# Output weights loaded after the last prompt scores, output products spread over two banks, up-projection turned in banks of its own

### Which function is being tuned?

```python
q_nope, q_pe, ckv, kpe = mla_project(rmsnorm(x, g_mix), pos, w_in, g_q, g_kv, w_uq)

def mla_attend(q_nope, q_pe, q_pos, k_pos, ckv, kpe, w_uk, w_uv):
    q_lat = jnp.einsum('bqhn,chn->bqhc', q_nope, w_uk)
    s = jnp.einsum('bqhc,btc->bhqt', q_lat, ckv) + jnp.einsum('bqhr,btr->bhqt', q_pe, kpe)
    s = s.astype(jnp.float32) * ATTN_SCALE
    s = jnp.where((k_pos[None, :] <= q_pos[:, None])[None, None], s, -1e30)
    p = jax.nn.softmax(s, axis=-1).astype(ckv.dtype)
    o_lat = jnp.einsum('bhqt,btc->bqhc', p, ckv)
    return jnp.einsum('bqhc,chv->bqhv', o_lat, w_uv)

x = x + o.reshape(B, T, N_HEADS * V_HEAD) @ w_o
x = x + moe_swiglu(rmsnorm(x, g_ffn), ...)
```

### What was edited?

The load of `WO` waits for the last prompt scores (`s_mm`) instead of the last copy of prompt outputs (`s_oc`). The output products use banks 5 and 6 in turn instead of bank 6 alone, so a result waits for the copy of the one before the last; the 32 steps are dealt out as 2, 4 for each of b = 1 to 6, and 6, instead of 0, 4 each, and 8, and TensorE waits for `WO` in b = 0 instead of b = 1. The turns of the up-projection use banks 2, 3, 4 and 7, which no key uses, so they no longer wait for the keys' copies; VectorE copies them instead of ScalarE, and does this and its query copies ahead of the first turn of the cached latents. The query turns then wait for the last four of these copies bank by bank.

```diff
@@ SyncE's queue
-        sp.wait_ge(s_oc, H // 2)
+        sp.wait_ge(s_mm, NAU)
         sp.wait_ge(ql_ev, 5)
         sp.dma_start(WO[:, :, :], a["mla_w_o"][0].rearrange("(k p) n -> p k n", p=P)).then_inc(wukvo_in, 16)
@@ ScalarE
-        for h in range(H):
-            for c in range(2):
-                n = 2 * h + c
-                if n % 4 == 3:
-                    act.wait_ge(uk_t, n + 1)
-                    src = PS[0:NOPE, 2 + n // 4 % 4, :].rearrange("p (i x) -> p i x", i=2)
-                    nc.scalar.copy(UKT[:, h - 1:h + 1, :], src).then_inc(uk_ev, 4)
         for h in range(1, H, 2):
@@ VectorE
-        turn_latents(0)
+        for g in range(H // 2):
+            dve.wait_ge(uk_t, 4 * g + 4)
+            V_.tensor_copy(UKT[:, 2 * g:2 * g + 2, :], PS[0:NOPE, up_key_bank(g), :].rearrange("p (i x) -> p i x", i=2))\
+              .then_inc(uk_ev, 4)
         for h in range(0, H, 2):
             dve.wait_ge(qt_t, h + 1)
             V_.tensor_copy(QTR[:, h, :], PS[0:QH, h % 8, 0:T]).then_inc(qt_dve, 1)
+        turn_latents(0)
@@ TensorE
-        pe.wait_ge(k_ev, H)
         for n in range(2 * H):
             h, c = n // 2, n % 2
             if n % 4 == 0 and n >= 16:
                 pe.wait_ge(uk_ev, n - 12)
-            nc.tensor.transpose(PS[0:NOPE, 2 + n // 4 % 4, (n % 4) * P:(n % 4 + 1) * P],
+            nc.tensor.transpose(PS[0:NOPE, up_key_bank(n // 4), (n % 4) * P:(n % 4 + 1) * P],
                                 WUK[:, c, h * NOPE:(h + 1) * NOPE], ident).then_inc(uk_t, 1)
 
-        pe.wait_ge(uk_ev, 2 * H)
+        pe.wait_ge(k_ev, H)
         for h in range(H):
+            if h in UP_KEY_BANKS:
+                pe.wait_ge(uk_ev, 20 + 4 * UP_KEY_BANKS.index(h))
             if h >= 8:
@@ project_out
-            if k == 0 and 1 <= i < 4:
-                pe.wait_ge(x_mixed, i)
+            if k == 0 and 2 <= i < 4:
+                pe.wait_ge(x_mixed, i - 1)
@@ the running sequences
         for b in range(NB):
-            if b == 1:
-                pe.wait_ge(wukvo_in, 16 * 3)
             if 0 < b < NB - 1:
                 decode_scores(b + 1)
-            elif b:
-                fill(b, 4)
             pe.wait_ge(d_exp, 2 * b + 2)
...
             if b:
                 latent_turn(b - 1)
-                fill(b, 2)
+            else:
+                pe.wait_ge(wukvo_in, 16 * 3)
+            fill(b, 2)
...
             if b:
-                fill(b, 2)
+                fill(b, 2 if b < NB - 1 else 4)
             else:
                 decode_scores(1)
@@ the banks and the list
+UP_KEY_BANKS = (2, 3, 4, 7)
+
+def up_key_bank(g):
+
+    return UP_KEY_BANKS[g % 4]
+
-MIX_UNITS = [b for b in range(1, NB - 1) for _ in range(4)] + [NB - 1] * 8
+MIX_UNITS = [0] * 2 + [b for b in range(1, NB - 1) for _ in range(4)] + [NB - 1] * 6
@@ mix_bank
-    return 6 if i < 4 else i - 1
+    return 5 + i % 2 if i < 4 else i - 1
```

### What does the profiler show before the change?

The page is one execution under the profiler, slowest core; times in us unless marked ns, Lnnn a source line. Parts: engine busy times, 40 slices in busy tenths (PEclk is TensorE's granted clock), DMA queues, the critical chain, the costliest instruction groups (busy, mean ns, idle before and its releaser), DMA issues.

```text
span 1385.4 us, 20013 instructions
## 1 busy us (share of the span) xinstructions
PE 1333.9 (96%) x6806; PEld 1105.9 (80%) x6806; DVE 981.4 (71%) x932; ACT 797.3 (58%) x773; POOL 159.7 (12%) x249
## 2 busy tenths in 40 slices
PE   8799999999999899979999999999999999999996
PEld 6789898979767677468888888888888888888884
DVE  5533334355558585258888888888889888888885
ACT  4433333344545433036777777777777777777773
POOL 2344430001300000120001001010010010100100
PEclk8899999999979899989999999999999999999998
DMA  9688877312340764669999999999999999999981
GB/s 288 199 261 225 273 214 216 110 69 75 84 116 1 233 173 107 231 261 354 376 363 371 398 379 376 383 361 405 378 367 401 375 375 383 369 399 379 366 325 38
DMA packets 168662, 382.89 MB, mean 276 GB/s; under 512 B 45419, under 2 KB 82875, under 8 KB 166307
## 3 DMA queue, kind: packets, MB, share of 16 engines
q1 hardware_dynamic: 160907, 360.79, 72.9%
q0 software_dynamic: 7712, 21.53, 5.5%
HBM read 373.24 MB, written 27.03 MB: 289 GB/s over the span
## 4 chain that ended last, share of the span: by engine, by line
PE 92%; DVE 3%; ACT 1%; DMA 1%; issue 1%; POOL 0%; SPq 0%; DVEq 0%; ACTq 0%; POOLq 0%
PE PS L1746 25%; PE PS L1747 25%; PE PS L1748 25%; PE PS L2052 3%; PE PS L2098 2%; PE PS L2170 1%; PE PS L1957 1%; PE PS L1947 1%; PE PS L2006 1%; DMA LR<-rotary_gathered 1%; PE PS L1771 1%; PE PS L1985 1%; PE PS L2085 1%; PE PS L2124 1%; PE PS L1920 1%
## 5 line engine op out<-in xcount | busy, mean ns | idle before, releaser
L1168 DVE TENSOR_TENSOR LOW<-RAW,UH 128x2048 fp32r<-128x2048 f32 x275 | 628.1, 2292 | 139.2 <-ACT UH L794 139.1
L794 ACT CAST UH<-RAW 128x2048 fp32r<-128x2048 f32 x275 | 526.3, 1915 | 245.0 <-PE PS L1748 245.0
L1746 PE MATMUL PS<-UH,XH 128*128 128x512 f32 (+1 forms) x768 | 288.0, 375 | 1.6 <-DVE XL L1621 1.6
L1747 PE MATMUL PS<-LOW,XH 128*128 128x512 f32 (+1 forms) x768 | 286.3, 373 | 0.0
L1748 PE MATMUL PS<-UH,XL 128*128 128x512 f32 (+1 forms) x768 | 285.7, 372 | 0.0
L1746 PEld LDWEIGHTS PS<-UH,XH 128*128 128x128 f32 x768 | 144.7, 188 | 27.3 <-DVE XL L1621 1.8
L1748 PEld LDWEIGHTS PS<-UH,XL 128*128 128x128 f32 x768 | 144.4, 188 | 25.5
L1747 PEld LDWEIGHTS PS<-LOW,XH 128*128 128x128 f32 x768 | 144.7, 188 | 24.5
L1746 PE MATMUL PS<-UH,ATH 128*128 128x512 f32 x352 | 138.6, 394 | 1.9 <-DVE ATL L1637 1.9
L1748 PE MATMUL PS<-UH,ATL 128*128 128x512 f32 x352 | 138.1, 392 | 0.0
L1747 PE MATMUL PS<-LOW,ATH 128*128 128x512 f32 x352 | 137.8, 391 | 0.0
(11 more groups left out here) (333 smaller groups left out, 1760.9 us busy)
## 6 DMA issues: line engine op xcount, KB each, us to landing
RAW<-in_moe_w_down SPq DMA_DIRECT2D x88, 1024.0 KB, 5.6
RAW<-in_moe_w_gate SPq DMA_DIRECT2D x64, 1024.0 KB, 5.6
RAW<-in_moe_w_up SPq DMA_DIRECT2D x64, 1024.0 KB, 5.5
RAW<-in_moe_w_gate SPq DMA_DIRECT2D x24, 768.0 KB, 7.6
RAW<-in_moe_w_up SPq DMA_DIRECT2D x24, 768.0 KB, 8.1
PAIR<-in_ffn_w_gate SPq DMA_DIRECT2D x11, 1024.0 KB, 7.0
PAIR<-in_ffn_w_up SPq DMA_DIRECT2D x11, 1024.0 KB, 9.9
RAW<-in_ffn_w_down SPq DMA_DIRECT2D x11, 1024.0 KB, 5.9
```

The costliest lines, as they stand in the source:

```text
L794: nc.scalar.copy(dst, src).then_inc(unit_high, 1)
L1168: V_.tensor_tensor(dst, src, high.bitcast(F32), ALU.subtract).then_inc(unit_low, 1)
L1746: mm(out, wh, xh, start=start, stop=False, skip_group_check=True)
L1747: mm(out, wh, xl, start=False, stop=False, skip_group_check=True)
```

### What were the times without the change?

| | before |
|---|---|
| median of 3 runs | 1378.93 us (1377.9 to 1389.25) |
| the profiled execution, its time | 1386.97 us |
| its span in the profile | 1385.4 us |
| mean granted TensorE clock | 0.969 |
| TensorE busy | 1333.9 us, 96% of the span |
| VectorE busy | 981.4 us, 71% |
| ScalarE busy | 797.3 us, 58% |
| the chain that ended last, TensorE's share | 92% |

### Did it help?

Faster: a run takes 0.63% less time than it did.

| | before | after |
|---|---|---|
| median of 11 runs | 1382.46 us (1377.90 to 1389.25) | 1374.30 us (1371.64 to 1376.61) |
| ratio, 95% interval | | 0.9937 (0.9918 to 0.9956) |
| the profiled execution, its time | 1386.97 us | 1375.65 us |
| its span in the profile | 1385.4 us | 1374.1 us |
| mean granted TensorE clock | 0.969 | 0.970 |

By the ratio the change gains 0.63%, which is 8.7 us of 1382.46 (6.1 to 11.3 us); the two medians lie 8.2 us apart. The first three runs of the kernel before had their median at 1378.93 us; with eight more it is 1382.46 us.

What follows compares the result with a forecast made beforehand. TensorE was taken to bound the kernel nearly everywhere, attention included. Gains of 0.7 + 3.3 + 0.8 + 0.5 = 5.3 us, plus some half a microsecond for the clock, gave 1378.9 - 5.9 = 1373.0 us, range 1368.0 to 1378.5.

Steps and rivals of the forecast that it cites:

- The early load: Batches 0 and 1: output weights issued some 10.5 us earlier, removing TensorE waits of 0.57 and 2.77 us; 3.3 us gained.
- The up-projection's turns: Key up-projection: own banks remove waits of 0.97 and 1.05 us, but VectorE becomes the pacer; only about 0.7 us arrives.
- The product steps moved to batch 0: Last batches: two product pairs moved to batch 0 take 0.9 us with them, half comes back there; 0.5 us net.
- The shared bank: Last batches: the wait of 0.78 us for the one shared bank goes, counted as 0.8 us.
- The clock: No place given: the clock falls less often with fewer waits, gaining some half a microsecond.
- The strongest way to the other side: VectorE's pace scatters TensorE waits, the clock falls longer, batch 0's early products stall on weights; 4 us lost, 3 won: 1380 us.

### Why was the prediction right in direction and time, and where its sum was off?

The forecast was 1373.0 us for the changed kernel, 5.9 us below the 1378.93 us known then. The changed kernel takes 1374.3 us; over eleven runs each the gain is 8.7 us (6.1 to 11.3), from 1382.46 us. The absolute time came so close in part because two errors stood against each other: the first three runs of the kernel before lay 3.5 us below its later median, and the sum of gains was too small by about 3 us.

The main cause of the measured gain is the earlier load of the output weights, which ends a wait in batch 1 and makes room for product steps in a wait of batch 0. With the load put back to its old place in the changed kernel, all else kept, TensorE waited 10.40 us for the weights in batch 0 and the kernel took 1383.71 us, no faster than the kernel before (1381.77 us in the same series; ratio 0.9999, 0.9974 to 1.0025). This shows that the gain needs the early load, not that the load brings all of it. The early load alone measured 2.9 us less (6.4 less to 0.6 more), with the second bank for the output products 4.3 us less (0.7 to 8.0), and with the two product steps moved to batch 0 as well 8.7 us less (5.0 to 12.3). That is already the gain of the whole change. The up-projection part alone measured 2.2 us less (4.7 less to 0.4 more); the traces show the 1.94 us that it takes out, but no time shows them on top of the other parts.

Term by term:

- **The early load, forecast 3.3 us.** Right in mechanism and near in size. The cache loads of batch 3 had shared the way with 4 MB of weights; the rotary keys took 11.4 us from their first issue to VectorE's turn of them, and 7.0 us with the weights already there. The wait of 2.77 us ahead of batch 1's context product is gone, and the stretch that holds it, from the end of batch 0's context product, fell from 15.39 to 11.65 us, 3.7 us. It was 14.99 to 16.32 us in the three kernels whose weights were still in flight there and 11.64 to 12.85 us in the five whose weights had landed. The Trainium skill, in "DMA: Bandwidth & Descriptors", section "Queues, rings and completion order", says that on each DMA engine the descriptors of one queue are consumed in ring order. The trace agrees: the keys issued behind the weights on SyncE's queue landed after them (weights at 473.4 us, keys at 478.6 us, by the ends of the waits for them).

- **The up-projection's turns, forecast 0.7 us of 2 us.** This step failed in its size: it came to 1.94 us. The forecast had VectorE as the pacer, by 0.69 us for each copy of turned weights and 4.53 us for its query copies. The eight copies took 4.86 us, 0.61 each, and the query copies 3.44 us, because the 4.53 us of before was TensorE's pace (its turns took 4.80 us) and not VectorE's. TensorE turned without a wait and the first query latent came 16.65 us after the first key product, where it had been 18.59 us.

- **The product steps moved to batch 0, forecast 0.5 us.** This step failed too. It took two steps for 0.9 us and charged half of that back in batch 0. A row of eight matmuls of this float32 product was read as eight steps of 0.46 us each; it is four steps of two passes, some 0.9 us each. Two fewer steps in the last batch shortened the end of the attention by 1.71 us, and in batch 0 they cost nothing: from the turns to the end of the first context product it took 9.05 us with the steps and 9.64 us without, since they fill a wait of 0.87 us and the context product behind them ran in 3.66 us instead of 6.69 us. Between two kernels with the early load whose turns both ran at full clock, one with the steps and one without, it was 19.1 and 19.2 us from these turns to batch 1's context product, so the steps were free there too.

- **The shared bank, forecast 0.8 us.** Right: the second bank shortened the last stretch by 1.03 us.

- **The clock, forecast half a microsecond.** No run isolates this term, and it was left without a place. Averaged over whole executions the granted clock was 0.974 in the eleven of the changed kernel and 0.974 in 58 of the kernel before, so the gain does not show as a higher mean clock. Within batch 0 it did differ. In all five kernels that wait right ahead of the context product, it ran for the most part at the half level (5.31 to 6.72 us, granted clock 0.54 to 0.69); in the two that put product steps there behind an early load it ran at the full level (3.62 and 3.66 us, 1.00 and 0.99). In one of these two the clock was at its full level already ahead of the steps; in the other, the changed kernel, the steps still ran at 0.50 and the product behind them at 0.99. The Trainium skill, in "TensorE: Matmul & The Clock Gate", section "What's actually happening", says that the gate sets the clock by how busy the engine has been recently. The traces agree only in part: behind the same wait of 2.44 us, eight turns took 1.94 us in four kernels, 1.38 and 1.39 us in two and 1.06 us in two. Each kernel left one trace, so how much of the gain is clock stays open.

The strongest way to the other side, forecast at 1380 us, had TensorE wait ahead of query latents and the early steps wait for their weights. Neither came, but the second was close: the wait ahead of the latents stayed at 0.61 us (0.62 us before), and the weights landed just as the steps began, with 0.26 us of wait for their first weight load.

One reading of the two traces would have misled. From the first query latent to the prompt's scores the kernel before shows 21.09 us at clock 0.76 and the changed one 16.24 us at 1.00, 4.9 us that look like the gift of the up-projection part. With TensorE's waits in the old kernel filled by idle turns, this stretch took 16.23 us, but the time did not move beyond its interval (ratio 0.9997, 0.9968 to 1.0025); with only the early load, both waits unfilled, it took 16.23 us as well, and with early load and two banks, unchanged code there, 24.34 us. The four stretches that the change does act on (up-projection turns, batch 0, batch 1, last batches) fell by 1.94 + 0.59 + 3.74 + 2.74 = 9.0 us, and that is the measured gain within its interval.

### What carries over to other kernels?

Ask of a large load not only whether its reader waits for it, but which small transfers are queued behind it: here 0.57 us of wait was on the weights' name and 2.77 us on the name of an engine that waited for keys behind them. A load's start is set by the last reader of the memory it lands on; tying it to that reader, and not to a later event that is handier, made room for work in a wait. Before a row of a trace is divided into steps, count the passes of one step, and before a difference of two traces is explained, look whether the granted clock made it.

### What did the runs show of the hardware that was not expected?

The granted clock of a stretch with the same work, the same code before it and TensorE busy throughout differed between kernels by as much as 16.23 us at 1.00 against 24.34 us at 0.65. In the slower of the two the clock stood at 0.50 from 379 to 395 us of the trace, although TensorE was busy in every part of these 16 us. The change's own gain is as large as that difference, so a single trace of a kernel of this kind does not tell a gain of half a per cent. A wait as short as 0.97 us stood right ahead of a fall from full to half level (eight turns in 1.06 us before it, the context product in 5.31 us behind it, where it takes 3.62 us at full clock); it began 1.2 us after the end of another wait of 2.44 us, and no run takes the two apart.
